# Token operands' low parts by an accumulating DMA, and plain feed-forward tiles' side work ordered tile by tile

## The edit

`b_lo` is no longer subtracted by VectorE. ScalarE writes the negated `b_hi` into `b_lo`, and GpSimd then issues a DMA that adds `b_new` to it, one transfer of 128 partitions x 1904 floats (952 KB) per k, with a semaphore `b_added[k]` each. The layouts of `b_hi` and `b_lo` turn from [7, k] to [k, 7], so that what one k writes is contiguous. VectorE waits for `b_added[k - 2]` before it normalises the k-th block into a buffer used before; TensorE waits for `b_added[k]` in the first product. The order of the steps changes: after each plain tile come its next weights, then the operand steps of the table `behind`, then, for an up tile, the low part of its hidden row; the first pair's sums stand behind the third up tile and its first weight split behind the last gate tile.

```diff
--- before.py
+++ after.py
@@ -282,7 +282,8 @@
         first_c = q["c"] + q["lo_c"]
         if first["fresh"]:
             steps[at + 1:at + 1] = first_c
-        steps[at:at] = q["sum"] + q["a"] + ([] if first["fresh"] else first_c)
+        else:
+            steps[at:at] = q["sum"] + q["a"] + first_c
         steps.extend(q["b"] + ([] if first["fresh"] else q["d"]))
         for p in run:
             q = prepared(p + 1)
@@ -300,9 +301,10 @@
         steps.extend([("s_hid", run[-1]), ("s_hid_hi", run[-1]), ("s_hid_lo", run[-1])])
 
     g0 = tile("gate", 0)
-    steps.extend([g0[0], *ahead(), ("norm_sum", 2), g0[1], ("norm", 2), g0[2], ("b_norm", 0)])
-    spread = [("b_sum", 0), ("b_norm", 1), ("b_lo", 0), ("b_sum", 1), ("b_norm", 2), ("b_lo", 1), ("b_sum", 2), ("b_norm", 3), ("b_lo", 2),
-              ("b_sum", 3), ("b_lo", 3)]
+    steps.extend([g0[0], *ahead(), ("norm_sum", 2), g0[1], ("norm", 2), g0[2], ("b_norm", 0), ("b_sum", 0), ("b_hi", 0)])
+    p = len(pairs)
+    behind = {("up", 0): [("b_norm", 1), ("b_sum", 1), ("b_hi", 1)], ("gate", 1): [("b_norm", 2)], ("up", 1): [("b_sum", 2), ("b_hi", 2)],
+              ("gate", 2): [("b_norm", 3), ("b_sum", 3), ("b_hi", 3)], ("up", 2): [("s_sum", p)], ("gate", 3): [("s_hi", (p, "a")), ("s_lo", (p, "a"))]}
     for f in range(N_FF):
         ms = range(f * HID, min(FT, (f + 1) * HID))
         plain = [(kind, m) for m in ms if m < PLAIN_FF for kind in ("gate", "up")][f == 0:]
@@ -310,14 +312,10 @@
             two = tile(kind, m)
             n = len(units) - 1
             early.add(n)
-            ahead_of = n + 2 if left > 1 else None
-            for part in range(2):
-                steps.append(two[part])
-                if ahead_of:
-                    steps.append((("hi", "lo")[part], ahead_of))
-                if spread:
-                    what, k = spread.pop(0)
-                    steps.extend([(what, k), ("b_hi", k)] if what == "b_sum" else [(what, k)])
+            steps.extend([two[0], ("hi", n + 2), two[1], ("lo", n + 2)] if left > 1 else two)
+            steps.extend(behind.get((kind, m), []))
+            if kind == "up":
+                steps.append(("hid_lo", m))
         pair_run([m for m in ms if m >= PLAIN_FF])
         residual(DOWN[f])
     if l == DEPTH - 1:
@@ -525,8 +523,8 @@
         assert top[0] <= size - 2 * KT * T
 
         b_words = 7 * KH * HALF
-        b_hi = region("b_hi", [P, 7, KH, HALF], F32R, at=-front)
-        b_lo = region("b_lo", [P, 7, KH, HALF], F32R, at=b_words - front)
+        b_hi = region("b_hi", [P, KH, 7, HALF], F32R, at=-front)
+        b_lo = region("b_lo", [P, KH, 7, HALF], F32R, at=b_words - front)
         top[0] = 2 * b_words - front
         w_sum = region("w_sum", [P, 3, KH, P])
         at_hid = top[0]
@@ -565,6 +563,7 @@
         p_g, p_c, p_par, p_set, p_bias, p_m = (sem(n) for n in ("p_g", "p_c", "p_par", "p_set", "p_bias", "p_m"))
         p_sq, p_add, p_xh, p_xl, p_mh = (sem(n) for n in ("p_sq", "p_add", "p_xh", "p_xl", "p_mh"))
         p_x = [sem(f"p_x{c}") for c in range(KT // 2)]
+        b_added = [sem(f"b_added{k}") for k in range(KH)]
         products, forks, joins = sem("products"), sem("forks"), sem("joins")
         sums_in, sums_hi, sums_lo = sem("sums_in"), sem("sums_hi"), sem("sums_lo")
         y_done, e_out, sel_set, p_xodd = sem("y_done"), sem("e_out"), sem("sel_set"), sem("p_xodd")
@@ -591,7 +590,7 @@
                 self.xmem_in = [s("xmem_in0"), s("xmem_in1")]
                 self.x_negd, self.x_ready, self.xo_hi_s = s("x_negd"), s("x_ready"), s("xo_hi_s")
                 self.hid_in, self.g_act_s, self.hid_hi_s, self.hid_lo_s = s("hid_in"), s("g_act_s"), s("hid_hi_s"), s("hid_lo_s")
-                self.b_in, self.b_hi_s, self.b_lo_s = s("b_in"), s("b_hi_s"), s("b_lo_s")
+                self.b_in, self.b_hi_s, self.b_neg = s("b_in"), s("b_hi_s"), s("b_neg")
                 self.b_normed = s("b_normed")
                 self.mk_stored, self.mv_stored = s("mk_stored"), s("mv_stored")
                 self.k_stored = [s("k_stored0"), s("k_stored1")]
@@ -867,10 +866,10 @@
                             for k in range(KH):
                                 wh, wl = w[0][:, KH * half + k, :], w[1][:, KH * half + k, :]
                                 if r == 0 and q["fresh"] and x == B11:
-                                    pe.wait_ge(S.b_lo_s, k + 1)
-                                mm(o, wl, b_hi[:, x, k, :], start=start and k == 0, stop=False, skip_group_check=not start)
-                                mm(o, wh, b_lo[:, x, k, :], start=False, stop=False, skip_group_check=not start)
-                                last = mm(o, wh, b_hi[:, x, k, :], start=False, stop=k == KH - 1, skip_group_check=not start)
+                                    pe.wait_ge(b_added[k], 16 * (l + 1))
+                                mm(o, wl, b_hi[:, k, x, :], start=start and k == 0, stop=False, skip_group_check=not start)
+                                mm(o, wh, b_lo[:, k, x, :], start=False, stop=False, skip_group_check=not start)
+                                last = mm(o, wh, b_hi[:, k, x, :], start=False, stop=k == KH - 1, skip_group_check=not start)
                             return last
 
                         pe.wait_ge(split_lo, q["na"] + 1)
@@ -1254,7 +1253,9 @@
                             if j == 0:
                                 tile_full(act, l, "co", KT - 1)
                             act.wait_ge(S.b_in, j + 1)
-                            af(b_hi[:, :, j, :], b_new[j % 2][:, 0:7, :], ACT.Copy).then_inc(S.b_hi_s, 1)
+                            af(b_hi[:, j], b_new[j % 2][:, 0:7, :], ACT.Copy).then_inc(S.b_hi_s, 1)
+                            act.wait_ge(S.b_hi_s, j + 1)
+                            af(b_lo[:, j], b_hi[:, j].bitcast(F32), ACT.Copy, scale=-1.0).then_inc(S.b_neg, 1)
                         elif kind == "s_hi":
                             split_pair(*j)
                         elif kind == "s_p1":
@@ -1547,7 +1548,6 @@
                             tile_read(dve, l, "up", j)
                             dve.wait_ge(S.g_act_s, j + 1)
                             v.tensor_tensor(hid[:], hid[:], g_act[:, j % 2, :], ALU.mult).then_inc(S.hid_in, 1)
-                            hidden_lo(j)
 
                     def hidden_lo(j):
 
@@ -1588,7 +1588,7 @@
 
                         x = b_new[k % 2]
                         if k >= 2:
-                            dve.wait_ge(S.b_lo_s, k - 1)
+                            dve.wait_ge(b_added[k - 2], 16 * (l + 1))
                         r = rstd[:].rearrange("p (h t) -> p h t", h=2)
                         for k_x, o in ((k, x[:, B11::B12 - B11, :]), (k + KH, x[:, B21:B22 + 1, :])):
                             v.scalar_tensor_tensor(out=o, in0=xT[:, k_x, :].rearrange("p (h t) -> p h t", h=2),
@@ -1630,12 +1630,6 @@
                             evacuate(j)
                         elif kind == "lo":
                             split(j)
-                        elif kind == "b_lo":
-                            if j == 0:
-                                tile_full(dve, l, "co", KT - 1)
-                            dve.wait_ge(S.b_in, j + 1)
-                            dve.wait_ge(S.b_hi_s, j + 1)
-                            v.tensor_tensor(b_lo[:, :, j, :], b_new[j % 2][:, 0:7, :], b_hi[:, :, j, :].bitcast(F32), ALU.subtract).then_inc(S.b_lo_s, 1)
                         elif kind == "s_sum":
                             sum_weights(j)
                         elif kind == "b_norm":
@@ -1664,6 +1658,8 @@
                             v.tensor_tensor(hid[:, HALF:T], hid[:, HALF:T], g[:, HALF:T], ALU.mult)
                             dve.wait_ge(unit_done, pairs[j]["nb"] + 1)
                             v.tensor_tensor(hid[:, 0:HALF], g[:, 0:HALF], pair_banks(j)["b"][:, 0:HALF], ALU.mult).then_inc(joins, 1)
+                        elif kind == "hid_lo":
+                            hidden_lo(j)
                         elif kind == "s_hid_lo":
                             hidden_lo(pairs[j]["m"])
                         elif kind == "pads":
@@ -1928,6 +1924,10 @@
                         nc.gpsimd.tensor_tensor(diag[at_row:at_row + HP, q], part[:, r:r + 1, :].bitcast(F32).broadcast_to([HP, NC_M - 1, L_M]),
                                                 own_chunk, ALU.mult).then_inc(S.diag_done, 1)
                     pool.wait_ge(S.diag_done, 7)
+                    for k in range(KH):
+                        pool.wait_ge(S.b_in, k + 1)
+                        pool.wait_ge(S.b_neg, k + 1)
+                        nc.gpsimd.dma_start(b_lo[:, k].bitcast(F32), b_new[k % 2][:, 0:7, :], accum_op=ALU.add).then_inc(b_added[k], 16)
 
 
 def kernel(**inputs):
```

## What the kernel has to compute

```python
xn = rmsnorm(x, g_ffn)
x = x + (jax.nn.silu(xn @ w_gate) * (xn @ w_up)) @ w_down
```

## Baseline

| what | value |
|---|---|
| median time | 1777.86 us |
| profiled execution, its own time | 1779.38 us |
| its span in the profile | 1777.6 us |
| PE (TensorE matmul) busy | 1723.5 us, 97% of the span, 13928 matmuls |
| DVE (VectorE) busy | 1117.7 us, 63% |
| ACT (ScalarE) busy | 705.1 us, 40% |
| POOL (GpSimd) busy | 21.6 us, 1% |
| the chain that ended last | PE 82%, DVE 10%, ACT 3%, issue 3% |

### Its profile

The page is one execution under the profiler, slowest core; times in us unless marked ns, Lnnn a source line. Parts: engine busy times, 40 slices in busy tenths (PEclk is TensorE's granted clock), DMA queues, the critical chain, the costliest instruction groups (busy, mean ns, idle before and its releaser), DMA issues.

```text
span 1777.6 us, 33634 instructions
## 1 busy us (share of the span) xinstructions
PE 1723.5 (97%) x13928; PEld 1649.1 (93%) x13928; DVE 1117.7 (63%) x2340; ACT 705.1 (40%) x1234; POOL 21.6 (1%) x22
## 2 busy tenths in 40 slices
PE   7999999999998999999999999999999989999996
PEld 7899889998898999999999988899889989999996
DVE  5675776544478658558566666745444884784764
ACT  4311445433344325335432134544333552452442
POOL 0100000000000000000001000000000000000000
PEclk9999999999999999999999999999999999999998
DMA  5322134223222323323332222242231223332332
GB/s 197 94 68 79 67 91 139 85 81 115 82 80 79 99 88 105 98 85 107 106 136 72 61 88 72 92 143 84 90 118 60 84 87 92 95 103 88 96 107 74
DMA packets 52638, 168.37 MB, mean 95 GB/s; under 512 B 6920, under 2 KB 9992, under 8 KB 51976
## 3 DMA queue, kind: packets, MB, share of 16 engines
q1 hardware_dynamic: 52488, 166.23, 30.0%
HBM read 155.02 MB, written 11.15 MB: 93 GB/s over the span
## 4 chain that ended last, share of the span: by engine, by line
PE 82%; DVE 10%; ACT 3%; issue 3%; DMA 0%; SPq 0%; DVEq 0%; ACTq 0%
PE proj L933 16%; PE proj L935 15%; PE proj L936 15%; PE proj L871 7%; PE proj L873 7%; PE proj L872 7%; PE work L1129 2%; PE work L1145 2%; DVE w_lo L1451 2%; PE work L1116 1%; PE proj L923 1%; PE work L976 1%; PE proj L924 1%; PE proj L925 1%; DVE s_a L1866 1%
## 5 line engine op out<-in xcount | busy, mean ns | idle before, releaser
L935 PE MATMUL proj<-xn_lo,w_hi 128*128 128x272 f32 x1376 | 372.9, 289 | 0.0
L936 PE MATMUL proj<-xn_hi,w_hi 128*128 128x272 f32 x1376 | 372.1, 289 | 0.0
L933 PE MATMUL proj<-xn_hi,w_lo 128*128 128x272 f32 x1376 | 295.8, 297 | 15.6 <-DVE w_lo L1427 9.5
L935 PEld LDWEIGHTS proj<-xn_lo,w_hi 128*128 128x128 f32 x1376 | 261.3, 190 | 0.0
L936 PEld LDWEIGHTS proj<-xn_hi,w_hi 128*128 128x128 f32 x1376 | 260.7, 189 | 0.0
L1451 DVE TENSOR_TENSOR w_lo<-raw,w_hi 128x1024 fp32r<-128x1024 f32 (+1 forms) x197 | 236.6, 1203 | 37.2 <-ACT w_hi L1189 36.0
L1189 ACT ACTIVATE w_hi<-raw 128x1024 fp32r<-128x1024 f32 (+1 forms) x197 | 202.0, 1033 | 134.2 <-PE proj L936 133.3
L933 PEld LDWEIGHTS proj<-xn_hi,w_lo 128*128 128x128 f32 x1376 | 216.7, 190 | 21.6 <-DVE w_lo L1427 9.5
L1538 DVE TENSOR_TENSOR xT<-xT,proj 128x272 f32<-128x272 f32 x160 | 62.8, 434 | 226.8 <-PE proj L936 226.8
L935 PE MATMUL proj<-hid_lo,w_hi 128*128 128x272 f32 x704 | 189.5, 288 | 0.0
L936 PE MATMUL proj<-hid_hi,w_hi 128*128 128x272 f32 x704 | 189.2, 288 | 0.0
(11 more groups left out here) (328 smaller groups left out, 3439.8 us busy)
## 6 DMA issues: line engine op xcount, KB each, us to landing
raw<-in_weights SPq DMA_DIRECT2D x270, 512.0 KB, 3.6
out_k_fm<-kh SPq DMA_DIRECT2D x8, 272.0 KB, 2.1
out_y_fm<-y SPq DMA_DIRECT2D x8, 272.0 KB, 2.4
m_in<-in_mem SPq DMA_DIRECT2D x2, 1024.0 KB, 7.9
bias<-in_bias SPq DMA_DIRECT2D x2, 1024.0 KB, 6.8
out_p_att_v<-vtok_a SPq DMA_DIRECT2D x8, 256.0 KB, 2.0
out_mk_fm<-mkT SPq DMA_DIRECT2D x8, 256.0 KB, 3.8
xkT<-in_mem_kT SPq DMA_DIRECT2D x8, 256.0 KB, 3.2
```

The source lines that it names most:

```text
L933: mm(pb[h][:, 0:HALF], wl, xh[:, a:b], start=first, stop=False)
L935: mm(pb[h][:, 0:HALF], wh, xl[:, a:b], start=False, stop=False)
L936: last = mm(pb[h][:, 0:HALF], wh, xh[:, a:b], start=False, stop=final)
```

## Expected

TensorE was taken to bound the kernel, busy for 1723.5 us of the 1777.6 us span. 1777.9 - 13.8 (waits and clock) + 3 (transfer not hidden) = 1767 us, between 1760 and 1783 us.

## Timing with the edit

Change in run time: +0.32%.

The changed kernel takes 1783.43 us (median; 1781.7 to 1784.22) against 1777.46 us before: 1.0032 times as long, 95% interval 1.0022 to 1.0042. It is slower, by about 6 us, 0.3%; 1767 us had been forecast. Executions of one kernel differ by some us, and a profile shows one of them.

The account below looks back on a forecast made before the run.

Parts of the forecast that it names:

- VectorE's full queue: At each layer's first pair, late w_lo keeps TensorE waiting, 7.8 us in two waits; TensorE starts after 3.90 us idle.
- room for four more passes per layer: ScalarE, busy 23.62 us of 50, was said to have room for four more passes of about 1.8 us.
- TensorE was said to stand still once per layer in this stage: In the stage touched, TensorE idles only at the first pair's first product: 7.8 us in two waits.
- The clock was to give back 2.4 and 3.6 us: Low granted clock behind the first-pair wait, 0.94 in layer 0 and 0.93 in layer 1, costs 2.4 and 3.6 us.
- The transfer was to land in 6.7 or 13.4 us: Each 952 KB accumulating transfer lands in 6.7 us, or 13.4 if reading the destination doubles traffic; 3 us allowed.
- At most 13.8 us: Upper limit of the gain, both first-pair waits and the clock loss behind them: 7.8 + 2.4 + 3.6 us.
- The slower way that was named: Transfer of 15 us or more holds VectorE at the third normalisation; about 1805 us; slower by over 2% had chance 0.07.

Follow-up runs that it names:

- the weights first: The whole change, but each b_hi with its negating pass stands behind the next plain tile's w_hi in ScalarE's list; 1763.35 us, ratio 0.992.

## Review

### Why the prediction was wrong

The forecast was 1767 us, faster by some 11 us; the kernel took 1783.4 us in place of 1777.5 us.

The main cause: in the changed order ScalarE makes each operand's high part b_hi, and its negative, ahead of the next tile's w_hi, and b_hi waits for VectorE's mixing, which stands behind the w_lo before. That closes a ring between the two engines, 9.0 us from one w_lo to the next where a tile of matmuls takes 6.0 us, and TensorE's waits for w_lo in the plain tiles rose from 1.0 to 5.2 us in layer 0 and from 1.0 to 5.1 us in layer 1. With b_hi and the negating moved behind the next w_hi, and nothing else altered, the kernel took 1763.4 us, 20 us less.

Point by point:

- The forecast held that VectorE's full queue makes TensorE wait 3.9 us at the first pair of each layer. That is right: with the subtractions gone, the waits for w_lo there fell from 7.8 to 1.3 us, and VectorE's busy time in the stretch of layer 0 from 41.86 to 32.77 us. But 2.5 us of waits for `sq`, ScalarE's copy of a finished product, came up at the same pairs, so that 4 us and not 7.8 was won.
- It held that ScalarE, busy for 23.62 us of 50, has room for four more passes per layer, and put nothing into its sum for them. This is the step that failed. The room was there (ScalarE was busy for 33.69 us of 50 when the kernel took 1763.4 us), but the share does not say what stands behind the passes. ScalarE worked its list in order, so a pass that waited held back the next w_hi even while the engine was idle: it was idle for 3.85 us ahead of b_hi with a w_hi behind it. The page "TensorE: Matmul & The Clock Gate" of the Trainium skill (section "Architectural detail: the array is 16× 32×32, not 1× 128×128") says that ScalarE and VectorE take their instructions strictly first in, first out. The trace agrees with that, with w_hi at 533.83 us behind b_hi and at 525.28 us where it stood ahead. What it cost is the 8.3 us more of waits for w_lo in the plain tiles.
- The new order was priced only for what it pulls forward (the first pair's sums and first split); what it pushes back, w_hi behind b_hi, was read past. TensorE was said to stand still once per layer in this stage, while the trace before also had 1.0 us per layer of waits for w_lo in the plain tiles, the ones that grew. The order by itself was as slow as the whole change: with it, but with VectorE subtracting and no transfer, the kernel took 1784.6 us. There the subtraction, and not the negating, fills out the ring (9.2 us a turn).
- The clock was to give back 2.4 and 3.6 us. That was too much, and the loss moved. Before, the low clock cost some 2.2 us at the first pair of layer 0 and 2.5 us in layer 1: 22 and 24 matmuls started 0.23 us apart in place of 0.125 (granted clock 0.50, the lower level). The 3.6 us had been read from a window that also held time in which TensorE stood still, already counted as the wait. Both came back, but in the changed kernel the clock fell to the lower level in the plain tiles, behind waits of 2.7 us: 0.97 over 50 us, by estimate 1.5 us in each layer.
- The transfer was to land in 6.7 or 13.4 us, with 3 us allowed for what it would not hide. It landed in 7.8 us, and no wait of TensorE or VectorE ended on it, so that term was nothing. The fourth of layer 0 was given out at 554.87 us and not near 548, but the first pair began later too, at 563.48 us. Copying the same bytes without adding took 4.2 us, less than the 6.7 us that had been scaled from the weights' rate, and the adding nearly doubled that. The page "DMA: Bandwidth & Descriptors" (section "Anatomy of one DMA — SWDGE (gpsimd) path") of the Trainium skill puts a transfer from GpSimd at a fixed 2.0 us and its bytes on top at 436 GB/s; by estimate from that page 974,848 bytes take 4.2 us, which the copy shows, and the adding one does not.
- At most 13.8 us were to be won. Such a gain was there to be had: with b_hi and the negating behind the next w_hi the kernel was 14.1 us faster than before. That the two numbers are so close is in part luck, as the clock's share in the 13.8 was over 1 us too large.
- The slower way that was named, VectorE standing until the first transfer has landed, did not happen in the changed kernel. With the weights first it did in small: VectorE waited 4.62 us for a transfer, and 0.8 us of that reached TensorE.

What the parts are worth by themselves: with negating pass and transfer in the old order of steps the kernel took 1780.7 us, 3 us more than before, and the 7.8 us wait at the first pairs turned into one of 7.9 us on the last transfer. With the new order, each b_hi behind the next w_hi, and VectorE subtracting, it took 1772.5 us. To gain 14 us it took a free VectorE, an open ring and the new order's earlier mixing: the last operand's transfer in layer 0 was given out at 555.06 us in the old order, and at 549.34 us in the kernel of 1763.4 us.

The stage is 2.0 and 1.7 us longer in the two layers, 3.7 us of the 6. The rest is not settled. The profiled execution of before took longer than its median (1779.4 against 1777.5 us) and that of after was the shortest, so the two traces show only 2 us of difference; in before's, a wait of 1.8 us (1.2 us after) and a granted clock of 0.96 (1.00 after) over 900 to 940 us, at the start of layer 1, made up for 2.2 us that after did not lose there.

### What to carry to other kernels

A busy share tells whether an engine can take a step, not where in its in-order list the step may stand: ask what waits behind it, and what it waits for. Where two engines feed each other, write the ring down with its durations and compare one turn with the time of the engine that must not wait; put what the bounding engine needs next ahead of what is needed later, on every engine of the ring. Work taken off one engine paid here only in the new order with the ring open: about 9 us there, 1 us (within the noise) with the ring closed, and in the old order nothing (3 us lost), where TensorE at the first pair waited for the transfer in place of the work.

A median over a whole program can hide what happens in one stage: the weight loads kept their 3.6 us on the page while they took twice as long beside the new transfers.

### What the runs showed of the hardware

An accumulating transfer of 952 KB from one on-chip buffer to another took 7.8 us to land in the changed kernel (7.7 to 9.6), a copying one 4.2 us. The weight loads beside them slowed down: in the 50 us of layer 0's plain tiles their median time to landing rose from 3.7 us (3.4 to 4.5) to 7.2 us (4.4 to 9.3), and no step of ScalarE there waited for one. In ten runs of the kernel with negating pass and transfer in the old order, time and granted clock went together: from 1776.9 us at a mean clock of 0.994 to 1784.5 us at 0.989.
